# Reordered preparation and frame loads, and more memory for layer 0's weights, in a two-layer streaming encoder

## The edit

- In the list of loads, the borders between "nat" loads (frames by rows, for the mean squares) and "cols" loads (frames by columns, for the tiles) move, the stores of the Toeplitz rows come behind the last "cols" load, and the later blocks of "intra" and "cout" come at ga0 in place of gs0.
- The memory "pair" is given a second name, "plain": from the load for k on to that for gs0 its twelve blocks of 512 KB are slots of the ring, once the last frames tile is done. Only two blocks of "intra" and "cout" keep homes of their own. The first split weight of layer 1 then waits for gs0.
- TensorE takes modulation pairs 4 to 6 within the first four frames tiles, pair 7 after tile 4, and the turn of the rows after tile 5.
- ScalarE's roundings and VectorE's low parts are issued earlier among the other work, and own_diagonals before recurrence(1).

```diff
@@ -67,7 +67,7 @@
 NWHOLE = INDEX["c0"]
 
 
-HOMES = {("intra", 0): 0, ("cout", 0): 1, ("intra", 1): 2, ("cout", 1): 3, ("intra", 2): 4}
+HOMES = {("intra", 0): 0, ("cout", 0): 1}
 EARLY = {"gs1": "c0", "gs2": "hv0", "gs3": "g0", "out0_0": "b0", "out0_1": "c1", "out0_2": "hv1"}
 GLU = [f"glu{i}" for i in range(4)]
 PAIRS = (0, 2, 1, 3)
@@ -85,16 +85,13 @@
     seq = [("ada", 0), ("fold", 0), ("ada", 1), ("cols", 0), ("ada", 2), ("cols", 1), ("fold", 1), ("ada", 3), ("cols", 2),
            ("ada", 4), ("fold", 2), ("cols", 3), ("ada", 5), ("ada", 6), ("fold", 3), ("ada", 7), ("cols", 4), ("bc", 0)]
     seq += [("ada", i) for i in range(8, 12)] + [("cols", 5)] + [("ada", i) for i in range(12, 16)] + [("cols", 6)]
-    nat = 0
-    for t in range(7, NTILE):
-        n = 4 if t == 7 else 2 if t < 10 else 1
-        seq += [("nat", i) for i in range(nat, nat + n)]  + [("cols", t)]
-        nat += n
-    seq += [("nat", i) for i in range(nat, NTILE)]
-    seq.insert(seq.index(("cols", 10)), ("samp", 0))
+    for nats, ts_ in (((0, 1, 2, 3), (7, 8)), ((4, 5, 6, 7), (9, 10)), ((8, 9), (11,)), ((10, 11), (12,)), ((12,), (13,)),
+                      ((13,), (14,)), ((14, 15), (15,))):
+        seq += [("nat", i) for i in nats] + [("cols", t) for t in ts_]
+    seq.insert(seq.index(("cols", 11)), ("samp", 0))
     ada = 16
     for name in DENSE:
-        if name in ("q2", "gs0"):
+        if name in ("q2", "ga0"):
             seq += [(x, i) for i in ((0,) if name == "q2" else (1, 2, 3)) for x in ("intra", "cout")]
         if name == "out0_0":
             seq += [("glu", i) for i in range(4)]
@@ -111,9 +108,9 @@
 def slots():
 
     at, held, count, ring = {}, {}, {}, 0
-    late = LOADS.index(("cout", 3))
+    plain_from, wide_from = [LOADS.index(("dense", INDEX[name])) for name in ("k", "gs0")]
     more = [HOME0 + 2, HOME0 + 3, HOME0 + 4]
-    wide_ring = []
+    plain_ring, wide_ring = [], []
     for n, what in enumerate(LOADS):
         if what[0] in ("fold", "bc", "samp"):
             continue
@@ -121,10 +118,14 @@
             s = NRAW + WIDE.index(what[1])
         elif what in HOMES:
             s = HOME0 + HOMES[what]
-        elif n > late:
+        elif n >= wide_from:
             if not wide_ring:
-                wide_ring = [(ring + i) % NRAW for i in range(NRAW)] + more
+                wide_ring = more + [(ring + i) % NRAW for i in range(NRAW)]
             s, wide_ring = wide_ring[0], wide_ring[1:] + wide_ring[:1]
+        elif n >= plain_from:
+            if not plain_ring:
+                plain_ring = list(range(PLAIN0, PLAIN0 + 2 * NPAIR)) + [(ring + i) % NRAW for i in range(NRAW)]
+            s, plain_ring = plain_ring[0], plain_ring[1:] + plain_ring[:1]
         else:
             s, ring = ring % NRAW, ring + 1
         count[s] = count.get(s, 0) + 1
@@ -134,6 +135,7 @@
 
 
 HOME0 = NRAW + len(WIDE)
+PLAIN0 = HOME0 + 5
 LOADS = loads()
 AT = slots()
 
@@ -242,8 +244,10 @@
         su_scratch = nc.dram_tensor("su_scratch", (DEC, 512), F32, kind="Internal").ap()
 
 
+        with nc.sbuf_tensor("pair", [P, NPAIR, 2, SLOT], F32R) as pair:
+            pass
+        plain = sb("plain", [P, 2 * NPAIR, SLOT])
         raw = sb("raw", [P, NRAW, SLOT])
-        pair = sb("pair", [P, NPAIR, 2, SLOT], F32R)
         hh = sb("hh", [P, KT, W], F32R)
         hl = sb("hl", [P, KT, W], F32R)
         late = sb("late", [P, 4608])
@@ -346,7 +350,7 @@
         def mods(l, part, k, s):
             return mod[:, ADA.index((l, part)), k, s:s + 1]
 
-        raw_in = [sem(f"raw{i}_loaded") for i in range(HOME0 + 5)]
+        raw_in = [sem(f"raw{i}_loaded") for i in range(PLAIN0 + 2 * NPAIR)]
         events = ("su_used samp_loaded ada_copied b_set b_copied vec_loaded const_loaded ada_used w_folded x_split split "
                   "filled pads_set y_ready outputs roped v_ready tail_kept h_re h_im mod_set dve_built "
                   "fold_in0 fold_in1 fold_in2 fold_in3 su_moved u_turned bc_loaded ident_loaded xin_set us_turned summed squared diag h_lo normed parts_made y_main su_stored h_set "
@@ -383,6 +387,8 @@
             s = AT[what][0]
             if s < NRAW:
                 return raw[:, s, :]
+            if s >= PLAIN0:
+                return plain[:, s - PLAIN0, :]
             if s >= HOME0 + 2:
                 return (coef[:, 0:SLOT], cos_mem[:, 0:SLOT], sin_mem[:, 0:SLOT])[s - HOME0 - 2]
             if s >= HOME0:
@@ -415,11 +421,13 @@
 
         def first_use(s):
 
+            if s >= PLAIN0:
+                return filled(f"u{NTILE - 1}")
             return (E["scaled"], 16) if s < HOME0 + 2 else (E["h_im"], 6)
 
         def pair_free(n):
 
-            return filled(DENSE[n - NPAIR] if n >= NWHOLE + NPAIR else f"u{NTILE - 1}")
+            return filled(DENSE[n - NPAIR] if n >= NWHOLE + NPAIR else "gs0")
 
         def pair_of(n):
 
@@ -539,7 +547,7 @@
                     sp.wait_ge(E["k_stored" if kind == "intra" else "c_stored"], 16 * (4 * L if kind == "intra" else 4))
                     src = scratch[0 if kind == "intra" else 1][:, SLOT * i:SLOT * (i + 1)]
                 sp.dma_start(slot((kind, i)), src).then_inc(loaded((kind, i))[0], 16)
-                if (kind, i) == ("nat", 15):
+                if (kind, i) == ("cols", 15):
                     store_toeplitz()
                 elif (kind, i) == ("dense", INDEX["c1"]):
                     store_state()
@@ -889,14 +897,13 @@
                         frames_step(t, kk)
                 if k < KT - 2:
                     first_turn(k + 2)
-                else:
-                    ada_pair(k - 2)
+                if k >= KT - 3:
+                    ada_pair(k - 1)
             frames_tile(4)
-            ada_pair(6)
+            ada_pair(7)
             frames_tile(5)
-            ada_pair(7)
+            ada_turn(1)
             frames_tile(6)
-            ada_turn(1)
             bias_row()
             frames_tile(7)
             bias_sum()
@@ -1243,47 +1250,43 @@
             act.wait_ge(E["b_set"], 1)
             for r, to in enumerate((powers, powers_im)):
                 act.activation(to[:, :, L - 1, :], b_one[:, r, :, :], ACT.Copy).then_inc(E["b_copied"], 1)
+            round_frames(6)
             gather(1)
-            round_frames(6)
             square_frames(0, 1, 2, 3)
             out(0)
             out(1)
             round_frames(7)
             out(2)
             out(3)
-            square_frames(4, 5)
             round_frames(8)
-            square_frames(6, 7)
+            square_frames(4, 5, 6, 7)
             out(4)
             out(5)
+            round_frames(9)
             out(6)
-            round_frames(9)
+            round_frames(10)
             out(7)
             set_inputs((0, 1, 2, 3))
-            square_frames(8)
-            round_frames(10)
-            square_frames(9)
+            square_frames(8, 9)
             square_sample()
             set_inputs((4, 5, 6, 7))
-            square_frames(10)
             round_frames(11)
-            square_frames(11)
+            square_frames(10, 11)
+            round_frames(12)
             out(8)
-            round_frames(12)
+            out(9)
             store_outputs()
-            out(9)
             square_frames(12)
+            round_frames(13)
             out(10)
-            round_frames(13)
             square_frames(13)
+            round_frames(14)
             out(11)
             set_toeplitz()
-            square_frames(14)
-            round_frames(14)
+            square_frames(14, 15)
+            round_frames(15)
             load_own()
-            square_frames(15)
             out(12)
-            round_frames(15)
             out(13)
             out(14)
             out(15)
@@ -1968,6 +1971,7 @@
             cmul(b_one[:, 0, :, :], b_one[:, 1, :, :], wide(sm(FR)), wide(sm(FI)),
                  bc_in[:, 0, :, :], bc_in[:, 1, :, :], tmp)
             dve.tensor_copy(TMP[0], TMP[1]).then_inc(E["b_set"], 1)
+            lo(5)
 
             def b_powers(half):
 
@@ -1983,9 +1987,8 @@
                 do(dve.tensor_tensor(part, wi, br, ALU.mult))
                 do(dve.tensor_tensor(im, im, part, ALU.add))
             b_powers(0)
-            lo(5)
+            lo(6)
             gather(1)
-            lo(6)
             b_powers(1)
             dve.tensor_copy(TMP[0], TMP[1]).then_inc(E["dve_built"], 1)
             set_mod(1)
@@ -1998,22 +2001,22 @@
             a_, _ = VEC["h0_re"]
             do(dve.tensor_tensor(first[:, :, 1, :], vecs[:, a_:a_ + 2 * NQ].rearrange("p (r q) -> p r q", r=2),
                                  decay[:, :].unsqueeze(1).to_broadcast([P, 2, NQ]), ALU.mult))
+            lo(8)
             biases()
-            lo(8)
             c_first()
             set_coef(NC)
             c_powers(0, 0)
+            lo(9)
             set_bias()
             c_powers(0, 1)
-            lo(9)
+            lo(10)
             c_powers(1, 0)
             turned_inputs(0, range(4))
```

(11 more changed lines are left out.)

## The computation

```python
for layer in range(DEPTH):
    mod = c @ w_ada[layer] + b_ada[layer]
    shift, scale, gate = jnp.split(mod[:, None, :], 3, axis=-1)
    h = rms_norm(x, norm_g[layer]) * (1.0 + scale) + shift
    if layer % 2 == 0:
        z = h @ w_in_even[e]
        q, k, v, g_a, u, g_s = jnp.split(z, EVEN_SPLITS, axis=-1)
        # attention with rope over a window of 128 frames -> o_a
        # SSM over all frames of u, then gelu and a gated linear unit -> o_s
        out = jnp.concatenate([o_a * silu(g_a), o_s * silu(g_s)], -1) @ w_out_even[e]
    else:
        z = h @ w_in_odd[o]
        b_g, c_g, hv, g_c = jnp.split(z, 4, axis=-1)
        yc, buf_new = short_conv(c_g * hv, buf, conv_w[o])
        out = (silu(g_c) * b_g * yc) @ w_out_odd[o]
    x = x + gate * out
y = rms_norm(x, final_g)
```

## The kernel as it stood

| | |
|---|---|
| median of 3 runs | 502.29 us (500.99 to 518.05) |
| the profiled execution's own time | 497.78 us |
| its span on the slowest core | 496.0 us (cores 485.3 to 496.0) |
| TensorE matmul busy | 434.0 us, 88% |
| VectorE busy | 297.5 us, 60% |
| ScalarE busy | 179.6 us, 36% |
| GpSimd busy | 117.1 us, 24% |
| mean granted TensorE clock, core of the profile | 0.958 |
| moved by DMA | 96.33 MB, mean 194 GB/s |

### Its profile

The page is one execution under the profiler, slowest core; times in us unless marked ns, Lnnn a source line. Parts: engine busy times, 40 slices in busy tenths (PEclk is TensorE's granted clock), DMA queues, the critical chain, the costliest instruction groups (busy, mean ns, idle before and its releaser), DMA issues.

```text
span 496.0 us, 8685 instructions; the slowest of 8 cores (485.3 to 496.0 us)
## 1 busy us (share of the span) xinstructions
PE 434.0 (88%) x3446; PEld 351.1 (71%) x3446; DVE 297.5 (60%) x622; ACT 179.6 (36%) x375; POOL 117.1 (24%) x82
## 2 busy tenths in 40 slices
PE   2899868899985889778978988999899999998991
PEld 2686546688874656555665676867599999998980
DVE  3555928987589188698144762413378476555533
ACT  2434117842232161223075543311153443333420
POOL 1500002101002000000000041310018797885710
PEclk9999988899997999998989979999999999999995
DMA  7995738826758746854767447779744854551003
GB/s 213 338 322 167 211 94 252 260 86 192 231 147 258 121 177 234 256 194 172 296 208 221 165 171 254 262 262 338 210 174 137 312 176 164 190 171 46 1 0 87
DMA packets 37804, 96.33 MB, mean 194 GB/s; under 512 B 5220, under 2 KB 16516, under 8 KB 37636
## 3 DMA queue, kind: packets, MB, share of 16 engines
q1 hardware_dynamic: 30624, 89.26, 55.6%
q10 hardware_dynamic: 7140, 6.52, 4.9%
HBM read 90.22 MB, written 5.55 MB: 193 GB/s over the span
## 4 chain that ended last, share of the span: by engine, by line
PE 56%; DMA 13%; DVE 11%; SPq 7%; ACT 5%; issue 5%; POOL 2%; POOLq 0%; DVEq 0%; ACTq 0%
PE banks L773 14%; PE banks L605 10%; PE banks L607 10%; PE banks L606 10%; DMA raw<-in_ada 6%; SPq L499 5%; DMA raw<-in_dense 3%; PE banks L997 3%; PE banks L571 2%; DMA raw<-ssm_scratch 2%; ACT raw L1231 2%; DVE ts L1828 2%; SPq L541 1%; PE banks L712 1%; POOL pair L1462 1%
## 5 line engine op out<-in xcount | busy, mean ns | idle before, releaser
L1462 POOL TENSOR_TENSOR pair<-raw,pair 128x1024 fp32r<-128x1024 f32 x25 | 62.0, 2498 | 167.1 <-ACT pair L1061 167.1
L605 PE MATMUL banks<-hh,pair 128*128 128x262 f32 (+1 forms) x320 | 92.1, 288 | 2.5 <-DVE hl L1842 1.4
L607 PE MATMUL banks<-hh,pair 128*128 128x262 f32 (+1 forms) x320 | 91.1, 285 | 0.0
L606 PE MATMUL banks<-hl,pair 128*128 128x262 f32 (+1 forms) x320 | 91.0, 284 | 0.0
L605 PEld LDWEIGHTS banks<-hh,pair 128*128 128x128 f32 x320 | 60.4, 189 | 5.2 <-issue 4.5
L773 PE MATMUL banks<-u_rows,raw 128*128 128x264 f32 (+1 forms) x208 | 57.6, 432 | 3.4 <-DMA raw<-in_dense 2.3
L607 PEld LDWEIGHTS banks<-hh,pair 128*128 128x128 f32 x320 | 60.5, 189 | 0.0
L606 PEld LDWEIGHTS banks<-hl,pair 128*128 128x128 f32 x320 | 60.4, 189 | 0.0
L773 PEld LDWEIGHTS banks<-u_rows,raw 128*128 128x128 f32 x208 | 39.7, 197 | 22.2 <-issue 9.3
L605 PE MATMUL banks<-pair,hh 128*128 128x512 f32 x72 | 30.2, 419 | 6.4 <-DVE hl L1612 6.3
L605 PE MATMUL banks<-pair 128*128 128x512 f32 x56 | 25.4, 454 | 8.8 <-DVE pair L1612 7.4
(11 more groups left out here) (319 smaller groups left out, 859.6 us busy)
## 6 DMA issues: line engine op xcount, KB each, us to landing
raw<-in_dense SPq DMA_DIRECT2D x48, 512.0 KB, 5.8
raw<-in_ada SPq DMA_DIRECT2D x42, 512.0 KB, 7.3
raw<-in_nat SPq DMA_DIRECT2D x16, 512.0 KB, 5.9
raw<-in_cols SPq DMA_DIRECT2D x9, 512.0 KB, 6.2
coef<-in_dense SPq DMA_DIRECT2D x6, 512.0 KB, 7.2
cos_t<-in_dense SPq DMA_DIRECT2D x6, 512.0 KB, 6.4
sin_t<-in_dense SPq DMA_DIRECT2D x6, 512.0 KB, 4.7
late<-in_fold SPq DMA_DIRECT2D x4, 512.0 KB, 13.8
```

Source lines behind the costliest of these rows:

```text
L605: pe.matmul(o, ah, bh, start=first_, stop=False)
L606: pe.matmul(o, ah, bl, start=False, stop=False)
L607: return pe.matmul(o, al, bh, start=False, stop=last_)
L1462: pool.tensor_tensor(low, slot(("dense", n)), hi.bitcast(F32), ALU.subtract)\
```

## Forecast, written ahead of the run

The prediction took TensorE to set the end over most of the run, with layer 0's inputs waiting for the Toeplitz stores. Earlier stores (7 us) plus twelve slots (8 us) gave 502.3 - 15 = 487.3 us, forecast as 487, range 480 to 498 us.

## Measured

Change in run time: -2.9%.

The changed kernel takes 486.98 us, the median of 4 runs (486.68 to 488.41), beside 501.98 us for the kernel before. The ratio is 0.9713 with a 95% interval of 0.9685 to 0.9741: 15 us by the medians, 2.9% by the ratio. The ratio is of the means of the fast executions, without the one of 518.05 us of the kernel before, which was in a slower state.

The account below looks back on a forecast made before the run.

Parts of the forecast that it names:

- TensorE's 13.7 us of waits for low parts: Frames stage: TensorE's stalls for low parts in "pair" (7.4 us) and "hl" (6.3 us), nearly all expected to go.
- The first term: Toeplitz stores ahead of layer 0's shifted inputs: an earlier start was to bring 7 us.
- moves up by half of what the tiles gain: Start of the 32 Toeplitz stores: estimated to come earlier by half of the frames tiles' gain, 7 us.
- The second term: Stage behind the stores: twelve more ring slots let loads run ahead, 8 us counted of 13.3 us of TensorE waits.
- the way to the other side: Stores start no earlier and the twelve-load burst delays loads needed first: 503 us; no chance of its own given.
- Layer 1 loses nothing by the later first split weight: Layer 1: its first split weight waits for gs0, where ScalarE has not begun to round, so no loss expected.
- the sum of 15 us: Whole kernel: 7 us from earlier stores plus 8 us from twelve slots, taking 502.3 to 487.3 us.

## Review

### Why the time fell by 15 us, and what the prediction had right and wrong

The main cause is that layer 0 starts 17 us earlier (medians of eight cores: its first projection, that of v, at 155.8 in place of 172.9 us), because both chains that it waits for end earlier. One is the 32 stores of the SSM's Toeplitz rows, for whose landing its shifted inputs wait: they start 16.4 us earlier, at 122.6 in place of 139.0 us. The other is TensorE's frames tiles, whose last matmul ends 17.7 us earlier, at 148.8 in place of 166.5 us. With the new order alone, without the twelve slots, the kernel took 484.6 us, 0.970 of the kernel before, as the whole change with 0.971. With the whole change, but the stores held until frames tile 13 was done, it took 498.7 us, 0.997 of the kernel before, although the tiles ended within 1 us of the whole change (149.7 against 148.8): so the stores are needed. That the tiles are needed too is read from the traces: in the kernel before, TensorE waited at most 1.1 us for the shifted inputs behind its tiles, on two cores not at all. No run moved the stores and left the tiles where they were.

**What bounds the change.** The prediction said that TensorE's 13.7 us of waits for low parts would go, but reach the end only as far as the stores move up, since layer 0's inputs wait for them. That step held: with the stores held back v started 10.8 us later and nearly the whole gain was gone. The other bound it did not state: the stores help only as far as the tiles end earlier. With VectorE's order put back, v followed the last tile by the same 5.84 to 5.85 us on every core, with no wait for the shifted inputs, and the kernel was 6 us slower than the whole change.

**The first term, 7 us for an earlier start of the stores, was mis-sized: it measured 14.8 us.** That is what the new order alone brought (1 - 0.9704 of 500.96 us; 11 to 18.5 by its interval), with v 14 us earlier; in the whole change v is 17 us earlier. The step that failed is the estimate that the stores' start "moves up by half of what the tiles gain". The tiles' end moved by 17.7 us, more than the 13.7 us of their waits (from what else is not broken down), and the stores' start by 16.4 us, nine tenths of it. In the traces the start moved by 14.5 us on the slowest cores, and only 7.4 of these are TensorE finishing the products for the rows earlier. 5.1 us are ScalarE's copy of the rows, which had stood behind a square whose load was issued at 131.22 us and is now issued at 107.59 us; 2 us are SyncE, which had stood ahead of the stores at a slot that a low part freed. The chain ran through the ring's slots, and the earlier loads freed them. With VectorE's order put back and the rest of the change kept, the kernel took 491.6 us and the stores still started 11.5 us earlier than before: most of it comes from the order of the loads, stores, roundings and modulation pairs, 4.9 us from VectorE's order. What in that larger part is the loads, the place of the stores, the roundings or the pairs was not separated.

**The second term, 8 us for the twelve slots, was wrong: it is nothing or a loss.** The prediction took TensorE's waits for modulation loads, scratch blocks and dense weights (7.9, 3.1 and 2.3 us) for the price of too few slots. The first two did go. But the slots let SyncE give out its loads in a burst, and the sample's readback, four small transfers from ScalarE's queue, took up to 18.8 us to land in place of 5.5; TensorE waited 12.8 us for it, and came back at the lower clock, 1.2 GHz. Without the slots seven of the eight cores did not wait for it, the eighth 1.1 us. The slots alone made the kernel slower by 0.65% (504.5 us, ratio 1.0065 with 1.0033 to 1.0098). The prediction had named this mechanism, loads that delay what is needed first, as the way to the other side, but had paired it with stores that start no earlier, and had looked for the delay among the loads, not at a small transfer of another engine. That the burst is the cause was shown by holding it, from the second block of the Toeplitz rows ("intra") on, until the readback had landed: the readback took 3.8 us and the kernel 477.5 us, 0.954 of the kernel before. Held two blocks, q2, q3 and a modulation pair sooner, it gained nothing (487.2 us), as TensorE then waited 10.8 us for that pair.

**Layer 1 loses nothing by the later first split weight.** It held in the traces: behind 330 us the slowest core's TensorE has the same four groups of waits as before, 6.4 us against 6.3.

So the sum of 15 us came out as measured, 487 us forecast and 486.98 measured, by two errors that cancel: a first term about 8 us too small, and a second at least 8 us too large. That the number was met is luck.

### What to carry to other kernels

Where a stage starts on the landing of a long row of transfers, follow the chain back from the first of them through every engine and through the slots of the load ring; what one engine gains on its own says little about how far it moves. Then look for the chain that ends just before it: here two ended within 2 us of each other, so a gain on one alone is mostly lost to the other. More slots for prefetch are worth the waits that they remove less the waits that their burst makes for small, urgent transfers: look for those on every queue, and hold the loads that are not needed soon until the urgent one has landed, but no load that is needed next.

### What the runs showed of the hardware

- A readback in four transfers of 16 KB took 3.4 to 3.8 us to land with SyncE's loads held and 9.3 to 18.8 us behind their burst (slowest cores), in the same kernel but for the hold, although it was issued by ScalarE and the burst by SyncE. From 183 to 187 us the DMA engines were busy for 0.56 of the time with the hold and for 1.00 without. Over the window from 180 to 215 us they moved 307 GB/s with the hold and 290 without: the hold did not cost throughput there.
- The 32 stores of 64 KB took 26 us to issue in the whole change and 22 us when they were held to start some 15 us later, with the same stores. The median of one was 0.7 us in both, but the longest 3.2 us in the first and 0.73 in the second; why is not shown.
